# Two fused model blocks on one core: scaling, storing and merging by halves of a tile

## The diff under test

- Opening (`norm1`) and `norm2`: scaled and split by halves of 512 tokens, the first half of all eight tiles first, after that half's root. `u` and `sk` units are ordered by half (`opening_tiles`), and the group of four is now all four channel tiles of the first half. All eight opening weight halves are split ahead of the roots; `fused_root` is made with Ln and Exp after the norm, not with Sqrt ahead of it. The last 19 of the 94 angle instructions come after the norm.
- `Plan.place`: the last of the four opening weight tiles is split one tile earlier; the tiles behind it follow the new first units. For `sk` this means: one split less at the first `sk` unit, and splits at the second, third and fourth.
- One gate tile (8 steps) goes from the attention of layer 1 (40 to 32) to S5 (16 to 24).
- Merges: silu and product are begun one step before the high part, and so before the read-out of the unit ahead. Layer 1 has rooms for four first tiles in place of two, all loaded at once. In layer 2 the last group norm is spread over six steps (with rooms of its own and two more table loads), and the weight loads behind the narrow tiles wait for the mixer's end, no longer for that norm.
- End: ScalarE scales three of eight tiles by the gain beforehand; VectorE scales halves of five tiles with the root read from a bank, GpSimd halves of three; SyncE's queue stores the first halves, ScalarE's the second.

```diff
+    def opening_tiles(self, kind, src, name, c0):
+        n = len(self.units)
+        for i in range(4):
+            self.channel_tile(kind, src, name, c0 + P * i, i)
+        self.units[n:] = sorted(self.units[n:], key=lambda u: u.n)
+        self.tiles[-1].opening = True
...
-            ahead, more = (1, 1) if t.narrow else (3, 4)
+            ahead, more = (1, 1) if t.narrow else (4, 3) if t.opening else (3, 4)
...
-        self.gate_tiles(1, "w_in", gates[0:10], (5, 6, 7))
+        self.opening_tiles("u", "h1", "w_in", 0)
+        self.gate_tiles(1, "w_in", gates[0:11], (5, 6, 7))
...
-GROUPED = [(kind, (i, n)) for kind in ("u", "sk") for i in range(2) for n in range(HALVES)]
+GROUPED = [(kind, (i, n)) for kind in ("u", "sk") for i in range(4) for n in (0,)]
...
-                    e.wait_ge(*k.at("rwkv_over"))
+                    mixer_over(k, e, 2)
...
+LAST_BY_POOL, LAST_ORDER = (0, 1, 2), (3, 4, 0, 5, 6, 1, 7, 2)
...
-    for i in opening[:2]:
-        act_weights(k, e, i)
+    for half in range(2):
+        for i in opening:
+            act_weights(k, e, i, (half,))
+    for kk in LAST_BY_POOL if name == "final2" else ():
+        e.wait_ge(*k.at("square", name, kk, None))
+        e.activation(s.x[:, kk, :], s.x[:, kk, :], ACT.Copy, scale=k.vec(s.gain, kk)).then_inc(*k.up("last_gained", kk))
...
+        if name == "final2":
+            e.activation(k.bank("norm", name, n), s.rows[:, half_cols(n)], ACT.Exp, scale=-0.5).then_inc(*k.up("last_root", n))
...
+    if s.out is None:
+        for n in range(HALVES):
+            e.wait_ge(*k.at("norm_scalar", name, "root", n))
+            for kk in range(KD):
...
+                e.scalar_tensor_tensor(out=scaled_half(s, kk, n), in0=s.x[:, kk, half_cols(n)], scalar=gain,
+                                       in1=s.rows[:, half_cols(n)], op0=ALU.mult, op1=ALU.mult).then_inc(
+                    *k.up("norm_vector", name, "scaled", kk, n))
+                if kk > 0:
+                    dve_split(k, e, name, kk - 1, n)
+            dve_split(k, e, name, KD - 1, n)
...
+def dve_last(k, e):
+    s = k.norm["final2"]
+    for n in range(HALVES):
+        e.wait_ge(*k.at("last_root", n))
+        for kk in range(KD):
+            if kk not in LAST_BY_POOL:
+                v = s.x[:, kk, half_cols(n)]
+                e.scalar_tensor_tensor(out=v, in0=v, scalar=k.vec(s.gain, kk), in1=k.bank("norm", "final2", n), op0=ALU.mult,
+                                       op1=ALU.mult).then_inc(*k.up("last_vector", kk, n))
...
+                e.tensor_tensor(v, v, s.rows[:, half_cols(n)], ALU.mult).then_inc(*k.up("last_pool", kk, n))
...
+def store_result(k, e, n):
+    for kk in LAST_ORDER:
+        e.wait_ge(*k.at("last_pool" if kk in LAST_BY_POOL else "last_vector", kk, n))
+        e.dma_start(channels(k.io["result"])[:, kk, half_cols(n)], k.norm["final2"].x[:, kk, half_cols(n)]).then_inc(
+            *k.landing(f"result_out{n}", kk))
+    e.wait_ge(*k.at(f"result_out{n}", LAST_ORDER[-1]))
...
 def pe_s5(k, e):
-    yield 16
+    yield 24
...
-ATTEND_STEPS = [40 * (i + 1) // len(ATTEND_ROUNDS) - 40 * i // len(ATTEND_ROUNDS) for i in range(len(ATTEND_ROUNDS))]
+ATTEND_STEPS = [32 * (i + 1) // len(ATTEND_ROUNDS) - 32 * i // len(ATTEND_ROUNDS) for i in range(len(ATTEND_ROUNDS))]
...
-        loads = [[(0, 0), (0, 1)], [(0, 2)], [(0, 3)], [(2, 0), (2, 1)], [(2, 2), (2, 3), (1, 0), (1, 1)], [(1, 2), (1, 3)]]
+        loads = [[(0, kk) for kk in range(4)], [(2, 0), (2, 1)], [(2, 2), (2, 3)], [], [(1, 0), (1, 1)], [(1, 2), (1, 3)]]
...
-        made = [["norm"], [(1, 0), "mean"], [(1, 1), "square"], ["affine", (1, 2)], [(1, 3)], [(2, 0)], [(2, 1)], [(2, 2)],
-                [(2, 3)], [(1, 4)], [(1, 5)], [(1, 6)], [(1, 7)]]
+        made = [[], ["mean"], [(1, 0), "centred"], [(1, 1), "square"], [(1, 2)], [(1, 3), "roots"], ["affine"], [(2, 0)], [(2, 1)],
+                [(2, 2)], [(2, 3)], [(1, 4)], [(1, 5)], [(1, 6)], [(1, 7)]]
...
+def merge_begun(layer):
+    steps = merge_steps(layer)
+    begun = [merge_tiles(made) for loads, made, key in steps[1:]] + [[]]
+    return begun, merge_tiles(steps[0][1])
...
 def act_merge(k, e, layer):
+        if "roots" in made:
+            e.preload_act_table_set(ROOTS)
             act_group_norm(k, e, NB - 1, 1)
+            e.preload_act_table_set(GATES)
...
         for i, kk in merge_tiles(made):
+            if MERGE_Z[layer][i] is not None:
                 e.wait_ge(*k.at("merge_vector", "gated", layer, i, kk))
+                act_merge_high(k, e, layer, i, kk, 1.0)
+        for i, kk in begun[n]:
+            act_merge_begin(k, e, layer, i, kk)
         yield key
...
 def dve_merge(k, e, layer):
         for i, kk in merge_tiles(made):
...
+        for i, kk in begun[n]:
+            dve_merge_gated(k, e, layer, i, kk)
         yield key
...
-    dve_s5_angles(k, e, s5)
+    angles = dve_s5_angles(k, e, s5)
+    next(angles)
     dense.run(dve_norm(k, e, "norm1"))
+    next(angles)
     dense.run(dve_s5(k, e, s5))
```

More of the change, by code:

```diff
@@ L619, in act_weights @@
         e.wait_ge(*k.at("dense", k.plan.tiles[t.before].last))
-    for half in range(2):
+    for half in halves:
         e.wait_ge(*k.at(f"weights_in{t.stages[half]}", i, half))
@@ L623, in act_weights, with pool_weights @@
         e.activation(k.weights(t)[:, 0, ks, :], k.staged(t, half), ACT.Copy).then_inc(*k.up("weight_high", i, half))
-def pool_weights(k, e, i):
+def pool_weights(k, e, i, halves=(0, 1)):
     t = k.plan.tiles[i]
-    for half in range(2):
+    for half in halves:
         ks = slice(half * t.kt // 2, (half + 1) * t.kt // 2)
@@ L1203, in dve_norm @@
+    if name == "final2":
+        dve_last(k, e)
+        return
     e.wait_ge(*k.at("norm_scalar", name, "root"))
     for kk in range(KD):
-        dst = s.out[:, kk, :] if s.out is not None else s.scaled[:, kk % 2, :]
-        gain = k.fused_gain[:, kk:kk + 1] if name == "norm2" else k.vec(s.gain, kk)
-        if s.out is None and kk >= 2:
-            e.wait_ge(*k.at("split_vector", name, kk - 2))
-        e.scalar_tensor_tensor(out=dst, in0=s.x[:, kk, :], scalar=gain, in1=s.rows, op0=ALU.mult, op1=ALU.mult).then_inc(
-            *k.up("norm_vector", name, "scaled", kk))
@@ L1211, in dve_norm @@
-        if s.out is None and kk > 0:
-            dve_split(k, e, name, kk - 1)
-    if s.out is None:
-        dve_split(k, e, name, KD - 1)
-    yield 0
-def dve_split(k, e, name, kk):
-    e.wait_ge(*k.at("split_high", name, kk))
-    e.tensor_tensor(k.h[:, 1, kk, :], k.norm[name].scaled[:, kk % 2, :], k.h[:, 0, kk, :], ALU.subtract).then_inc(
-        *k.up("split_vector", name, kk))
+        e.scalar_tensor_tensor(out=s.out[:, kk, :], in0=s.x[:, kk, :], scalar=k.vec(s.gain, kk), in1=s.rows, op0=ALU.mult,
+                               op1=ALU.mult).then_inc(*k.up("norm_vector", name, "scaled", kk))
@@ L1228, in pool_norm @@
         yield norm_steps(name)
-    for i in k.plan.splits[0] if name == "norm1" else ():
-        pool_weights(k, e, i)
-    yield 0
+    for half in range(2):
+        for i in k.plan.splits[0] if name == "norm1" else ():
+            pool_weights(k, e, i, (half,))
+    if name == "final2":
+        s = k.norm[name]
+        for n in range(HALVES):
+            e.wait_ge(*k.at("norm_scalar", name, "root", n))
+            for kk in LAST_BY_POOL:
+                v = s.x[:, kk, half_cols(n)]
+                e.wait_ge(*k.at("last_gained", kk))
+                e.tensor_tensor(v, v, s.rows[:, half_cols(n)], ALU.mult).then_inc(*k.up("last_pool", kk, n))
+    yield 0
+def store_result(k, e, n):
[4 more added lines that the diff above has]
+    e.wait_ge(*k.at(f"result_out{n}", LAST_ORDER[-1]))
 def sp_norm(k, e, name):
@@ L1241, in sp_norm @@
     elif name == "final2":
[L1242 to L1246 removed]
+        store_result(k, e, 0)
     yield 0
@@ L3599, in act_merge @@
 def act_merge(k, e, layer):
-    s = k.merge[layer]
     mixer_over(k, e, layer)
@@ L3626, in dve_merge, with act_merge_high @@
+def act_merge_high(k, e, layer, i, kk, scale):
+    e.activation(k.src[f"branch{layer}{i}"][:, 0, kk, :], merge_input(k, layer, i, kk), ACT.Copy, scale=scale).then_inc(
+        *k.up("merge_scalar", "high", layer, i, kk))
 def dve_merge(k, e, layer):
-    s = k.merge[layer]
     if layer == 1:
         mixer_over(k, e, layer)
-    for loads, made, key in merge_steps(layer):
-        if "norm" in made:
+    begun, at_once = merge_begun(layer)
+    for n, (loads, made, key) in enumerate(merge_steps(layer)):
+        if "centred" in made:
@@ L3700, in sp_merge, with sp_merge_load @@
         yield key
+def sp_merge_load(k, e, layer, i, kk):
+    s, gates = k.merge[layer], k.io["gates_first" if layer == 1 else "gates_second"]
+    free = room_free(k, layer, i, kk)
+    if free is not None:
+        e.wait_ge(*free)
+    if (i, kk) in s.y_in:
+        y, stored = MERGE_Y[layer][i]
+        e.wait_ge(*k.at(stored))
```

(10 more changed lines are left out.)

173 lines of the change are left out of this document (91 added, 82 removed).

## The program it belongs to

```python
def hybrid_layer(x, ...):
    h = rmsnorm(x, norm_g)
    u_a, z_a, q_b, ..., z_b, cq_c, ..., z_c, gate_pre = split(h @ w_in)
    y_a = s5_mixer(u_a, ...) * silu(z_a)
    y_b = mlstm_mixer(q_b, ...) * silu(z_b)
    y_c = dsa_mixer(cq_c, ...) * silu(z_c)      # picks 256 keys per query, then attends
    branch = einsum('blnw,nwd->blnd', stack([y_a, y_b, y_c]), w_branch)
    return x + sum(sigmoid(gate_pre) * branch, axis=2) @ w_out

def hybrid_layer_2(x, ...):
    h = rms_norm(x, norm_g)
...
    y_sb, y_rw = y_sb * silu(sb_gate), y_rw * silu(rw_gate)
    y_ssd = rms_norm(y_ssd * silu(z), ssd_norm_g)
    merged = g_sb * (y_sb @ w_out_sb) + g_ssd * (y_ssd @ w_out_ssd) + g_rw * (y_rw @ w_out_rw)
    return x + merged @ w_o

result = rms_norm(hybrid_layer_2(rms_norm(hybrid_layer(x), final_norm_g)), final_g)
```

## The kernel as it stood

| | us |
|---|---|
| three runs | 2926.90, 2928.03, 2930.65 |
| median | 2928.03 |
| the profiled execution's own time | 2927.94 |
| its span, first to last instruction | 2926.7 |

### Profiler output for the unedited kernel

The page is one execution under the profiler, slowest core; times in us unless marked ns, Lnnn a source line. Parts: engine busy times, 40 slices in busy tenths (PEclk is TensorE's granted clock), DMA queues, the critical chain, the costliest instruction groups (busy, mean ns, idle before and its releaser), DMA issues.

```text
span 2926.7 us, 48287 instructions
## 1 busy us (share of the span) xinstructions
PE 2745.0 (94%) x20205; PEld 1521.5 (52%) x20438; DVE 1480.3 (51%) x2420; ACT 1161.1 (40%) x2091; POOL 1070.6 (37%) x934
## 2 busy tenths in 40 slices
PE   7999999999999989989899999899999999998997
PEld 3564555564446534436455445544444767673443
DVE  8963423316985342140677556762267455555212
ACT  4214324436874443242787322222144222325221
POOL 2313221120120148332777325776223112313661
PEclk9999999999999999999999999999999999999999
DMA  3733111120221364203000211232022112116322
GB/s 138 139 100 109 44 47 37 41 82 8 81 91 40 111 227 134 97 30 109 23 19 32 81 48 51 78 97 75 30 76 87 42 35 89 35 42 248 115 94 87
DMA packets 122458, 230.56 MB, mean 79 GB/s; under 512 B 15936, under 2 KB 37056, under 8 KB 122240
## 3 DMA queue, kind: packets, MB, share of 16 engines
q1 hardware_dynamic: 99200, 189.18, 20.3%
q10 hardware_dynamic: 23040, 38.28, 3.7%
HBM read 162.79 MB, written 63.44 MB: 77 GB/s over the span
## 4 chain that ended last, share of the span: by engine, by line
PE 55%; POOL 6%; DVE 4%; ACT 3%; issue 2%; DMA 1%; SPq 0%; POOLq 0%; DVEq 0%; ACTq 0%
PE bank L601 37%; PE bank L604 1%; PE bank L3042 1%; PE bank L3035 1%; POOL arena L2448 1%; POOL arena L632 1%; PE bank L1986 1%; PE bank L1968 1%; PE bank L2317 1%; PE bank L2569 1%; PE bank L3025 1%; POOL arena L2446 1%; PE bank L2327 1%; PE bank L561 1%; PE bank L2340 1%
## 5 line engine op out<-in xcount | busy, mean ns | idle before, releaser
L601 PE MATMUL bank<-arena 128*128 128x512 bf16 (+1 forms) x7800 | 1762.7, 382 | 59.7 <-DVE arena L853 17.2
L601 PEld LDWEIGHTS bank<-arena 128*128 128x128 bf16 (+2 forms) x8016 | 779.1, 98 | 1014.7 <-issue 70.6
L632 POOL TENSOR_TENSOR arena<-arena 128x512 bf16<-128x512 f32 (+2 forms) x364 | 493.1, 1376 | 1180.1 <-ACT arena L623 1179.6
L658 ACT ACTIVATE arena<-bank 128x512 f32<-128x512 f32 x144 | 85.2, 592 | 427.2 <-PE bank L601 410.4
L623 ACT ACTIVATE arena<-arena 128x512 bf16<-128x512 f32 (+2 forms) x364 | 204.6, 613 | 11.0 <-DMA arena<-in_dense 7.0
L604 PE MATMUL bank<-arena 128*128 128x256 bf16 (+1 forms) x1152 | 121.8, 269 | 0.0
L604 PEld LDWEIGHTS bank<-arena 128*128 128x128 bf16 x1152 | 110.4, 98 | 11.3
L853 DVE SCALAR_TENSOR_TENSOR arena<-arena,bank 128x512 f32<-128x512 f32 x80 | 54.3, 685 | 121.9 <-PE bank L601 91.9
L859 DVE TENSOR_TENSOR arena<-bank,arena 128x512 f32<-128x512 f32 x32 | 22.1, 691 | 158.5 <-PE bank L601 139.2
L883 POOL TENSOR_TENSOR arena<-arena 128x512 f32<-128x512 f32 x64 | 81.0, 1267 | 56.6 <-DVE arena L851 40.7
L1481 DVE TENSOR_TENSOR arena<-arena 128x16 f32<-128x16 f32 (+9 forms) x182 | 96.7, 531 | 6.4
(11 more groups left out here) (401 smaller groups left out, 3833.5 us busy)
## 6 DMA issues: line engine op xcount, KB each, us to landing
arena<-in_dense SPq DMA_DIRECT2D x356, 256.0 KB, 3.0
gates_first<-arena ACTq DMA_DIRECT2D x72, 256.0 KB, 2.1
arena<-gates_first SPq DMA_DIRECT2D x36, 512.0 KB, 5.1
gates_second<-arena ACTq DMA_DIRECT2D x72, 256.0 KB, 2.1
arena<-gates_second SPq DMA_DIRECT2D x36, 512.0 KB, 4.7
arena<-in_xT SPq DMA_DIRECT2D x16, 512.0 KB, 4.8
y_first<-arena SPq DMA_DIRECT2D x2, 2048.0 KB, 7.1
arena<-y_first SPq DMA_DIRECT2D x8, 512.0 KB, 7.6
```

The costliest lines, as they stand in the source:

```text
L601: op = e.matmul(out, w[:, a, own, u.m0:u.m0 + u.mw], k.operand(u.src, b, kk, u.n), start=kk + n == 0, stop=kk == u.kt - 1 and n == 2)
L632: e.tensor_tensor(w[:, 1, ks, :], k.staged(t, half), w[:, 0, ks, :], ALU.subtract).then_inc(*k.up("weight_low", i, half))
L658: e.activation(k.gate_out[:, slot, :], ps, ACT.Copy).then_inc(*done)
```

## Timing with the edit

Change in run time: -0.61%.

| | median us | runs, lowest to highest us |
|---|---|---|
| kernel before | 2928.86 | 2926.90 to 2930.65 |
| changed kernel | 2912.68 | 2904.67 to 2913.87 |

The ratio is 0.9939, 95% interval 0.992 to 0.9958: 16 us faster, inside the forecast range and two thirds of the forecast gain of 24. The profiled execution of the changed kernel took 2913.87 us, span 2912.5.

What follows compares the result with a forecast made beforehand. TensorE was taken to bound the kernel, busy 2745.0 of 2926.7 us, so only its waits and slower-clock stretches could move. Terms -6 - 1 + 5 - 24 + 4 - 2 = -24 gave 2904 us, range 2888 to 2920.

Steps and rivals of the forecast that it cites:

- Opening, -6: Opening: TensorE's first group starts near 31 instead of 36.8 us, 6 us gained (-7.5 to -4.5).
- S5, -1: S5: the moved gate steps remove TensorE's wait for VectorE at line 1265, 1 us gained (-1.3 to +1.5).
- Attention, +5: Attention: eight more rounds without a dense step lengthen waits for the exponential, 5 us lost (0 to +10.3).
- slower rival: Attention: emptier rounds bring TensorE's clock down over a third of the stage, 45 us lost, 2949 in all; chance 5%.
- Merges, -24: Both merges: early silu and product, rooms and earlier weights end waits and slower clock, 24 us gained (-29.8 to -13).
- step time of 3.3 to 3.5: Merges: us ScalarE and VectorE need per tile step once tiles overlap, against 2.6 for TensorE's unit.
- about 6 together: Merges: us left of the waits for lines 853 and 3648, from 17.2 and 3.6.
- merges stay in step: Merges: ScalarE and VectorE decide every unit, only the head waits go, -10 instead of -24, 2918; chance 20%.
- Behind layer 1, +4: norm2 and final1: a third GpSimd pair delays final1's sum, TensorE waits and slows, 4 us lost (-2 to +6).
- End, -2: End: the first store starts about 2.4 us earlier, less 0.5 for smaller rows, 2 us gained (-3 to -1).
- rival of stores that don't overlap: End: sixteen 256 KB stores wait on their two queues, 16.8 us in place of 10.4, 2911; chance 3%.
- free queues: Attention and final1: empty rounds get filled and GpSimd's pair falls in a gap, 2894; chance 10%.

Runs made afterwards that it cites:

- e5_pool: Changed kernel with GpSimd's second four weight low parts in the opening held until VectorE's third scaled half has its low part; 2910.8 us.
- e7_att40: Changed kernel with the gate tile put back from S5 into attention (40 steps there, 16 in S5); 2918.56 us.
- e2_roots: Changed kernel with the roots of the last group norm made one step earlier in layer 2's merge; 2908.73 us.
- e3_final1: Changed kernel with four dense steps in place of three for each tile of final1; 2899.5 us.
- e6_instep: Changed kernel with layer 1's silu and product made again in the tile's own step, rooms and loads kept; 2917.32 us.
- e11_all: The edits of e10_swap and of e3_final1 together, on the changed kernel; 2892.5 us.
- e13_rooms: Changed kernel with the first four tiles of layer 1's merge loaded one after the other again; 2924.85 us.
- e10_swap: Changed kernel with some layer 2 merge loads behind the weights and, in both merges, the next tile's silu and product ahead of this tile's high and low part; 2900.43 us.
- e4_sk: Changed kernel with the weight tiles behind the sk group split where the planner put them before; 2928.44 us.

## Review

### Why the prediction was right or wrong

**Opening, -6: right, -5.6.** By its own steps: three VectorE steps, each held until a GpSimd low part had ended, and the group at 31.2. e5_pool took the cause away and got 2.5 at the group's start. The row had shown it before the change: 0.17 against 1.08 beside GpSimd. The Trainium skill, page "SBUF — State Buffer", section "Who interferes with whom", says that a VectorE instruction with two inputs in SBUF contends with a GpSimd one that reads SBUF, and one with at most one such input doesn't, outside VectorE's two-port modes. The trace agrees for the first: 1.44 to 1.64 against 0.74 for scaled halves, while line 859 with a bank operand takes 0.69 beside GpSimd's differences and 0.68 without. The angles' TENSOR_SCALAR of 128x16, with one tensor input, went from 0.17 to 1.08 too (23.69 in the kernel before); whether it ran in such a mode no view shows.

**S5, -1: right, -1.2**, with 0.7 of the wait left, as at the worse end that was named. e7_att40 shows that the moved steps carry it. One step was off: VectorE was ready at 106.17, not 104.3. Its norm ended 1.9 earlier, about as forecast, but from there it needed 55.4 us, 5.7 more than before, where 4 stood for the 19 moved angle instructions. Five of these stood beside GpSimd's next low parts, at 1.02 to 1.08 us in place of 0.17. How much of the difference is theirs no run isolates; in e7_att40, where all 19 were through before GpSimd began, it is 4.1.

**Attention, +5: mechanism right, size 3.1.** Eight more empty rounds brought two more waits, 11 for 9, and 2.4 us, not 8 x 0.6. From matmul 3000 to 3300 all eleven profiles with 32 steps take 159.0 us, the two with 40 steps 155.9 and 156.0, so the size is firm. The clock stayed at 1.00 here, and the slower rival fell by its time. The sign that was named for it, any clock under 1.00 in attention, did come in six of those eleven profiles (e2_roots, e3_final1, e5_pool, e6_instep, e11_all, e13_rooms): 3.4 us at 0.50, from 859.0 in e5_pool. It cost nothing, since TensorE's slower matmuls filled a wait that stood there anyway (1.77 us in the changed kernel at 862.85, 0.16 in e5_pool).

**Merges, -24: wrong by 8, though inside its ends.** The sum came to -15.7, and its parts failed in different steps. The step time of 3.3 to 3.5 was worked out as if silu and product lay beside the tile's other half; ScalarE's and VectorE's queues put them one behind the other, 4.29. The product was also taken at its 1.37; begun a step earlier, six of layer 1's twelve lie beside GpSimd's low part at 2.23 to 2.32, and the mean is 1.74. So of the read-out's waits begun-early ended 3.6 us in layer 1 (6.5 in e6_instep, 2.9 after). Layer 1 got 10.5 of its 14.4 from the rooms (e6_instep): the earlier trace rows showed TensorE's wait for the low part, and I took rooms to be worth 5.7, but what the rooms removed was ScalarE's wait for tiles, and with it two low-clock stretches, the one of the earlier trace rows at 1023.60 and one at 1054.40. In the kernel before (ScalarE's waits in 990 to 1066, and the second stretch):

```profile
ACT arena L3615 <- DMA arena<-gates_first: 11.1, 2, 6.8
...
1054.40:1057.70 3.30, 3.30 (x10) 1.04 (x8) 2.18 (x3) 2.00 (x2) 1.83 (x1) 0.50 0.38 105
```

In the changed kernel this merge has neither.

Layer 2 got 1.3, or nothing that its spread lets one tell: I had put the weights some 10 us earlier. Measured against their neighbours they were asked for 8.0 us earlier (2638.79 for 2659.39, less the 12.6 by which all was earlier there), but among 12.4 MB on a DMA that was nearly full, and the norm's logarithm, moved behind the weights in ScalarE's queue, kept one of five banks. The waits named, "about 6 together", fell to 3.6 (2.9 and 0.7), but with the new one they are 13.8. The rival "merges stay in step" was right on layer 2, and e10_swap shows what it takes to leave it.

**Behind layer 1, +4: right, 6.0 at its bound.** In the eight other profiles with this stage unchanged it is +3.4 to +5.4. The group began 2.4 earlier, line 1157 waited 6.9 where "some 6" stood, and the clock fell behind it (0.50, the second window row). One sentence of the working was false: the row's stretch from 1281.46 to 1293.29 holds four additions and one pair, not five additions. The sum of 11.8 fits both. The first addition is the one of the earlier trace rows; behind it GpSimd ran, in the kernel before:

```profile
1283.78 2.28 POOL L632 TENSOR_TENSOR arena<-arena 128x512 bf16<-128x512 f32 x2
1286.01 7.23 POOL L1136 TENSOR_TENSOR arena<-arena 128x1024 f32<-128x1024 f32 x3
```

The chain as a whole, 18.4 us for five additions and three pairs, begins 3.9 us later against the group than before: ScalarE's high parts by halves end 17.9 us behind the group's start, where they ended 14.5 behind it, and the squares come only after them. That part of the delay the prediction did not have.

**End, -2: right, -2.0.** The first store starts 2.6 earlier against the last sum, and the DMA runs at 379 for 404 GB/s. The rival of stores that don't overlap fell.

**Not forecast: +1.3 in sum**, three stretches of -2.7, +2.3 and +1.7 in stages that the change doesn't touch. The granted clock is 0.50 in other places there (2123.5 to 2126.9 in the window rows, at full speed before). The +1.7 belongs to this execution: ten of the eleven experiments' profiles have the 164.2 us of the kernel before in that stretch. They nearly cancel; a sum by waits can't foresee them.

The forecast of 2904 missed 8.7 us, and the merges' 8 are nearly all of it. Two numbers beside the sum were off: the free queues' "5 + 5 less" should be 5 and some 6 by the terms' own ends, and the 181.7 us without work hold gaps where matmul records are missing (20205 for 20438 weight loads).

### What to carry to other kernels

When work is begun a step earlier, follow each engine's queue across the step's border: if the last thing of one step and the first of the next are producer and consumer, nothing overlaps yet. Ask of each wait of the bounding engine what its releaser waited for, down to the load; removing the named releaser (e2_roots) moves the wait, removing the load's wait (the rooms, e6_instep) ended most of it. And a move that makes a group start earlier needs all that the group reads to be as early (e4_sk), and meets the next engine that is late (e5_pool).

### What was not expected of the hardware

The same instructions ran at either clock in two executions. e10_swap and e11_all are the same program up to attention; in the stretch from 110.90 to 121.10, S5's work with TensorE busy throughout, the first was granted 1.00 and the second 0.50, 2.4 and 1.2 GHz (windows of e10_swap, then of e11_all). Just ahead of it TensorE had stood for ScalarE for 1.66 us in the first and 1.88 in the second.

```profile
110.90:121.10 10.20, 10.20 (x108) 8.23 (x107) 8.72 (x44) 3.71 (x8) 3.51 (x1) 1.00 0.29 33
```

```profile
110.90:121.10 10.20, 10.20 (x61) 7.39 (x61) 8.73 (x44) 3.88 (x8) 3.51 (x1) 0.50 0.05 8
```

108 matmuls against 61 in the same time, some 5 us, in e11_all's profiled execution (2901.07 us, where its others were 2888.89 to 2892.85). What decides it no run here shows. So two profiled executions can differ by as much as a term of the sum, and terms are better read stage by stage than from the total.
